# Expert weights laid out in 4 KB runs instead of 8 KB, and the flip of the gated rows ahead of the copy of the scatter's places

## The chip, the cores and the metric

The kernel runs on one core of a Trainium2 chip, alone. The metric is the device time of one execution in microseconds (us); what counts is its median over several runs.

## What is computed

One step of a one-layer decoder: a mixer (gated DeltaNet and Mamba-2 heads), a layer norm, and a mixture of experts (MoE) with a second layer norm. The change touches the MoE alone. There each of 1,088 tokens picks 2 of 32 experts; an expert is three weight matrices of 2 MB, in fp32:

```python
def block(args):
    tok, e = args
    xb = h[tok]
    return (jax.nn.silu(xb @ w1[e]) * (xb @ w3[e])) @ w2[e]
```

and the outputs of both experts, times their gates, are added into the token's row.

## The kernel before

The program runs in stages, with a barrier of all engines between them. The mixer takes the first 850 us. Then comes the router stage (L2303 to L2462), which ranks the tokens by expert; the expert stage (L2480 to L2713); and the last stage, a layer norm of nine tiles (L2735 on).

**Blocks.** The sorted tokens form blocks of up to 96 rows, each block with one expert. Here there are 33 blocks, numbered 0 to 32. A block needs six pieces of weights of 1 MB each: four of w1 and w3 together (`w13`, pieces a to d) and two of w2 (`w2`, pieces a and b). SBUF holds three sets of six.

**SyncE** (SP) issues all weight pieces, 198 in number, on one hardware DMA queue. The first 18 go out in the router stage (L2309, L2311), with nothing to wait for. In the expert stage a piece of block n (L2498 for w13, L2501 for w2) is issued when TensorE has used up the same piece of block n - 3 (semaphores `e_up`, `e_out`). SP takes them strictly in the order written. In memory a piece is now 128 rows of 8 KB, one row for each partition.

**TensorE** runs up(n), the products with w13 (L2583, 192 matmul records), then down(n-1), the products with w2 (L2599, 96 records), then up(n+1). up(n) waits piece by piece for w13 (`W`), down(n) for w2, for the transposed gated rows (`e_hT`) and for the eviction of the block before (`e_eo0` to `e_eo2`). The last down has lines of its own (L2621).

**VectorE**, in the loop over b: `x_flip(b+1)` transposes the gathered token rows (L2676), `take(b+2)` copies the places of the rows to be gathered (L2670), `gate(b)` makes the gated product (L2682, L2684), `mark(b-1)` copies the places and gates for the scatter (L2689, L2690) once the scatter before it has landed (`e_st`), and `h_flip(b)` transposes the gated rows (L2696) once down(b-1) is done (`e_out`).

**ScalarE** takes the tanh (L2637) and evicts down's result times the gates (L2644), after `mark` and after the scatter before.

**GpSimd** issues three gathers (L2551) and three accumulating scatters (L2558) for each block, as indirect DMAs on a software queue; their rows are 1 KB long. The weights' queue and this one are served by the same 16 DMA engines.

Of the kernel before, what the change touches and what calls it, by code (L numbers as in the profile page):

```python
# [13 lines left out]
P = 128  # L14
D = 1024
KT = D // P
# [15 lines left out]
E, EG, EPG = 32, 4, 8  # L32
DE = 512
BLK = 96
CG = 32
# [4 lines left out]
NSET = 3  # L40
UP_SET = E % NSET
# [84 lines left out]
def program(nc, a):  # L126
    ctx = ExitStack()
    with ctx:
# [23 lines left out]
        W = {n: nc.alloc_semaphore(name=n) for n in [f"w13{q}{s}" for q in "abcd" for s in range(NSET)] + [f"w2{h}{s}" for h in "ab" for s in range(NSET)]}  # L152
# [2100 lines left out]
        w13 = [[A(P, 2, 4, 2 * P) for _ in range(4)] for _ in range(NSET)]  # L2253
        w2 = [[A(P, 2, D) for _ in range(2)] for _ in range(NSET)]
# [48 lines left out]
        with nc.Block() as block:  # L2303
            @block.sync
            def _(e):
                e.dma_start(lnrow[:], a["ln_rows"][:, 2:4, :]).then_inc(S["r_in"], 16)
                for s in range(NSET):
                    for q in range(4):
                        e.dma_start(w13[s][q].rearrange("p k j n -> p (k j n)"), a["w13"][s, q]).then_inc(W["w13" + "abcd"[q] + str(s)], 16)  # L2309
                    for h in range(2):  # L2310
                        e.dma_start(w2[s][h].rearrange("p k n -> p (k n)"), a["w2"][s, h]).then_inc(W["w2" + "ab"[h] + str(s)], 16)  # L2311
                e.wait_ge(S["r_in"], 16)

            @block.scalar
# [154 lines left out]
        w13 = [[A(P, 2, 4, 2 * P) for _ in range(4)] for _ in range(NSET)]  # L2469
        w2 = [[A(P, 2, D) for _ in range(2)] for _ in range(NSET)]  # L2470
# [18 lines left out]
        with nc.Block() as block:  # L2489
            def last_block(e):  # L2490
                return e.value_load(table[0:1, 0:1], min_val=E, max_val=NBMAX - 1)

            @block.sync
            def _(e):
                last = last_block(e)

                def load13(q, s, src):
                    e.dma_start(w13[s][q].rearrange("p k j n -> p (k j n)"), src).then_inc(W["w13" + "abcd"[q] + str(s)], 16)  # L2498

                def load2(h, s, src):  # L2500
                    e.dma_start(w2[s][h].rearrange("p k n -> p (k n)"), src).then_inc(W["w2" + "ab"[h] + str(s)], 16)  # L2501

                def first_down(ex):
                    for h in range(2):
                        e.wait_ge(S["e_out"], 2 * (ex - NSET) + h + 1)
                        load2(h, ex % NSET, a["w2"][ex, h])

                for ex in range(NSET, E):
                    for q in range(4):
                        e.wait_ge(S["e_up"], 4 * (ex - NSET) + q + 1)  # L2510
                        load13(q, ex % NSET, a["w13"][ex, q])
                    if ex > NSET:
                        first_down(ex - 1)

                def of(t, b, lo, hi):
                    return e.value_load(t[0:1, bass.ds(b - E, 1)], min_val=lo, max_val=hi)

                def later13(q, ex):
                    load13(q, UP_SET, a["w13"][bass.ds(ex, 1), q].rearrange("x p m -> p (x m)"))

                def later2(h, s, ex):
                    load2(h, s, a["w2"][bass.ds(ex, 1), h].rearrange("x p m -> p (x m)"))

                with e.Fori(E, last + 1) as b:
                    up_free = of(free13, b, 1, 4 * NBMAX)
                    ex = of(source, e.snap(b + 1), 0, E - 1)
                    for q in range(4):
                        e.wait_ge(S["e_up"], up_free + q)
                        later13(q, ex)
                    down_free = of(free2, b, 1, 2 * NBMAX)  # L2530
                    before = of(source, b, 0, E - 1)
                    for h in range(2):
                        e.wait_ge(S["e_out"], down_free + h)
                        later2(h, DOWN_SET, before)
                ex_end = of(source, e.snap(last + 1), 0, E - 1)
                for h in range(2):
                    e.wait_ge(S["e_out"], 2 * (E - NSET) + h + 1)
                    later2(h, UP_SET, ex_end)
# [116 lines left out]
            @block.vector  # L2655
            def _(e):
                last = last_block(e)

                def place(n):
                    return e.value_load(order[0:1, bass.ds(n, 1)], min_val=0, max_val=NBMAX)  # L2660

                def column(t, at):
                    return t[:, :, bass.ds(at, 1)].rearrange("p r x -> p (r x)")

                def take(n, first=False):
                    at = place(n)
                    if not first:
                        e.wait_ge(S["e_x"], 48 * n)
                        e.wait_ge(S["e_xT"], n)
                    e.tensor_scalar(idx[:], column(slot, at), 1.0, None, ALU.mult).then_inc(S["e_idx"], 1)  # L2670

                def x_flip(n, first=False):
                    e.wait_ge(S["e_x"], 48 * n + 48)
                    if not first:
                        e.wait_ge(S["e_up"], 4 * n)
                    e.transpose(xgT.rearrange("p k (r b) -> p k r b", b=CG), xg.rearrange("p r (k b) -> p k r b", b=CG)).then_inc(S["e_xT"], 1)  # L2676

                def gate(n, first=False):
                    e.wait_ge(S["e_th"], n + 1)
                    if not first:  # L2680
                        e.wait_ge(S["e_hT"], n)
                    e.scalar_tensor_tensor(hm, th, 1.0, up_out[:, :, 0:P], ALU.add, ALU.mult).then_inc(S["e_s"], 1)  # L2682
                    e.wait_ge(S["e_s"], n + 1)
                    e.tensor_tensor(hm, hm, up_out[:, :, P:2 * P], ALU.mult).then_inc(S["e_hm"], 1)  # L2684

                def mark(n):
                    at = place(n)
                    e.wait_ge(S["e_st"], 48 * n + 16)
                    e.tensor_scalar(oidx[:], column(slot, at), 1.0, None, ALU.mult)  # L2689
                    e.tensor_scalar(gsel, column(sgate, at), 1.0, None, ALU.mult).then_inc(S["e_og"], 1)  # L2690

                def h_flip(n, first=False):
                    e.wait_ge(S["e_hm"], n + 1)
                    if not first:
                        e.wait_ge(S["e_out"], 2 * n)
                    e.transpose(hT.rearrange("p c (r b) -> p c r b", b=CG), hm.rearrange("p r (c b) -> p c r b", b=CG)).then_inc(S["e_hT"], 1)  # L2696

                take(0, first=True)
                x_flip(0, first=True)
                take(1)  # L2700
                x_flip(1)
                take(2)
                gate(0, first=True)
                h_flip(0, first=True)
                with e.Fori(1, last + 1) as b:
                    x_flip(e.snap(b + 1))
                    take(e.snap(b + 2))
                    gate(b)
                    mark(e.snap(b - 1))
                    h_flip(b)  # L2710
                at = place(last)
                e.tensor_scalar(tok_last[0:BLK], listed[0:BLK, 0, bass.ds(at, 1)], 1.0, None, ALU.mult)
                e.tensor_scalar(gsel_last[0:BLK], listed[0:BLK, 1, bass.ds(at, 1)], 1.0, None, ALU.mult).then_inc(S["e_og"], 1)  # L2713
# [141 lines left out]
def layouts(i):  # L2855

    f = {k: np.asarray(v) for k, v in i.items()}
    x = np.concatenate([f["x_sample"].reshape(TS, D), f["meta_tokens"], f["x_prompt"][0]], 0)
# [3 lines left out]
    def kp(m):  # L2862
        return m.reshape(-1, P, m.shape[1]).transpose(1, 0, 2)

    def rows(*v):
# [17 lines left out]
        "ln_rows": rows(f["ln1_g"][0], f["ln1_b"][0], f["ln2_g"][0], f["ln2_b"][0]),  # L2883
        "w_out": kp(f["w_out"][0]),
        "w_router": kp(np.concatenate([f["router_g"][0], f["router_e"][0]], 1)),
        "w13": np.stack([f["w1"][0], f["w3"][0]], 2).reshape(E, 4, 4, 2, CG, 2, 4, P).transpose(0, 2, 1, 4, 3, 6, 5, 7).reshape(E, 4, P, KT * 2 * P),
        "w2": f["w2"][0].reshape(E, 4, 2, 2, CG, D).transpose(0, 2, 1, 4, 3, 5).reshape(E, 2, P, -1),
        "state_gdn": f["state_gdn"][0].transpose(1, 2, 0, 3),
        "state_ssd": f["state_ssd"][0].reshape(SB, GH, 2, SP_, SN).transpose(1, 4, 0, 2, 3).reshape(GH, SN, SB, P),
    }  # L2890
# [24 lines left out]
```

## Time and profile before

| | |
|---|---|
| runs before | 1500.67 us median of 3 (1500.1 to 1501.69) |
| the profiled execution | 1500.76 us, of which the span is 1498.8 us |
| TensorE busy | 1391.8 us (93% of the span), mean granted clock 0.972 |
| DMA moved | 324.39 MB, of which the queue of SP 300.59 MB |
| router stage | about 852 to 885 us |
| expert stage | about 887 to 1455 us |
| last stage | about 1456 us to the end |

Times in the profile count from the start of the span. The expert stage is more than a third of the span. The profile shows for each slice how busy the 16 DMA engines were and how many GB/s they moved. A DMA's time to landing runs from its issue until the last of the 16 engines reports its share. A row of the timeline merges neighbouring instructions of one line, gives the start and the time from the first's start to the last's end, and, in brackets, the idle time before with what ended it.

### The profile page before, as it was taken

The numbers are of one execution on the slowest core, as the hardware profiler recorded it, in microseconds if no ns is written. First come the engines' busy times: TensorE is split into PE (matmuls) and PEld (weight loads), VectorE is DVE, ScalarE is ACT, GpSimd is POOL, SyncE is SP. The second block draws the span as 40 slices with busy tenths as digits, with TensorE's granted clock in tenths as the row PEclk, the third lists the DMA queues.
The fourth block names the chain that finished last, engine by engine and source line by source line (L and its number), as shares of the span: only waits on it lengthen the run. The fifth ranks groups of instructions, "written<-read, shape, count | busy, mean of one in ns | idle before, by whom it ended". The sixth has DMA issues, their size and how long they took to land. (4 is left out here: it accounts for less than half of the span.)

```text
span 1498.8 us, 33453 instructions
## 1 busy us (share of the span) xinstructions
PE 1391.8 (93%) x13775; PEld 978.2 (65%) x13775; DVE 669.8 (45%) x1337; ACT 309.7 (21%) x843; POOL 570.4 (38%) x453
## 2 busy tenths in 40 slices
PE   8999999989998999999999579999999989999864
PEld 4688888866676677888777345666666656666531
DVE  3756888833325557766666441211211211111117
ACT  1311010122103444444442100101001000100015
POOL 4212424312223325554333113444544544445435
PEclk9999999999998999999999879999999999999987
DMA  6343233353136132221321499999999999999935
GB/s 245 88 110 96 62 89 89 75 172 95 64 95 246 71 99 110 79 87 65 113 92 43 161 419 362 392 396 399 400 395 402 399 392 394 396 395 392 372 92 213
DMA packets 130611, 324.39 MB, mean 216 GB/s; under 512 B 48528, under 2 KB 86876, under 8 KB 103912
## 3 DMA queue, kind: packets, MB, share of 16 engines
q1 hardware_dynamic: 110440, 300.59, 53.3%
q0 software_dynamic: 18944, 18.27, 5.6%
q10 hardware_dynamic: 1152, 4.52, 0.8%
q8 instruction: 48, 0.79, 0.2%
q14 instruction: 27, 0.22, 0.1%
HBM read 284.08 MB, written 47.74 MB: 221 GB/s over the span
## 5 line engine op out<-in xcount | busy, mean ns | idle before, releaser
L2583 PE MATMUL bank<-sb_arena 128*32 128x256 f32 x6336 | 354.6, 383 | 11.7 <-DVE sb_arena L2684 5.7
L2583 PEld LDWEIGHTS bank<-sb_arena 128*32 128x32 f32 x6336 | 229.6, 111 | 130.9 <-issue 15.6
L507 PE MATMUL bank<-sb_arena 128*128 128x276 f32 x1008 | 235.0, 396 | 0.0
L2558 POOL DMA_INDIRECT d_acc<-sb_arena,sb_oidx x96 | 152.0, 1583 | 198.1 <-ACT sb_arena L2644 169.5
L507 PEld LDWEIGHTS bank<-sb_arena 128*128 128x128 f32 x1008 | 191.4, 190 | 43.6
L2599 PE MATMUL bank<-sb_arena 128*32 128x256 f32 x3072 | 173.1, 380 | 11.9 <-ACT sb_arena L2644 11.3
L2599 PEld LDWEIGHTS bank<-sb_arena 128*32 128x32 f32 x3072 | 110.2, 110 | 71.4 <-ACT sb_arena L2644 14.4
L2551 POOL DMA_INDIRECT sb_arena<-d_x,sb_idx x105 | 108.8, 1036 | 114.4 <-DVE sb_idx L2670 50.9
L2689 DVE TENSOR_SCALAR sb_oidx<-sb_slot 128x3 int32 x32 | 5.6, 174 | 299.1 <-DMA d_acc<-sb_arena,sb_oidx 298.7
L2644 ACT ACTIVATE sb_arena<-bank,sb_arena 128x256 f32<-128x256 f32 x96 | 38.5, 472 | 415.6 <-DVE sb_arena L2690 410.9
L1267 PE MATMUL bank<-sb_arena 128*128 128x512 f32 (+1 forms) x256 | 119.8, 597 | 0.0
L2676 DVE STREAM_TRANSPOSE sb_arena<-sb_arena 128x768 f32<-128x768 f32 x34 | 33.3, 979 | 141.8 <-PE bank L2583 72.6
L585 DVE SCALAR_TENSOR_TENSOR sb_arena<-sb_arena 128x1040 f32<-128x1040 f32 x60 | 94.5, 1575 | 2.1
L1036 PE MATMUL bank<-sb_arena 128*128 128x384 f32 (+1 forms) x256 | 85.4, 486 | 6.0 <-DVE sb_arena L1814 6.0
L2126 POOL TENSOR_TENSOR sb_arena<-sb_arena,sb_mask 128x512 f32<-128x512 f32 x48 | 65.7, 1374 | 32.5 <-PE bank L1148 20.2
L1036 PEld LDWEIGHTS bank<-sb_arena 128*128 128x128 f32 x256 | 48.0, 194 | 37.1 <-DVE sb_arena L1814 6.9
L2103 POOL TENSOR_TENSOR sb_arena<-sb_arena,sb_phalf 128x4 f32<-128x4 f32 (+1 forms) x9 | 9.1, 1010 | 162.5 <-DVE sb_arena L1742 162.5
L458 PE MATMUL bank<-sb_arena 128*128 128x368 f32 x192 | 62.9, 489 | 6.7 <-DMA sb_arena<-xT 6.7
L1267 PEld LDWEIGHTS bank<-sb_arena 128*128 128x128 f32 (+1 forms) x256 | 42.8, 184 | 37.3 <-issue 36.7
L380 ACT ACTIVATE sb_arena<-sb_arena 128x1104 f32<-128x1104 f32 x20 | 22.5, 1125 | 206.2 <-DVE sb_arena L586 206.1
L1553 ACT ACTIVATE sb_arena<-bank 128x256 f32<-128x256 f32 (+1 forms) x102 | 38.6, 379 | 124.1 <-PE bank L1148 121.5
L1884 DVE TENSOR_TENSOR sb_arena<-sb_arena,bank 128x256 f32<-128x256 f32 (+1 forms) x102 | 41.3, 413 | 46.5 <-PE bank L1170 31.0
(385 smaller groups left out, 1835.6 us busy)
## 6 DMA issues: line engine op xcount, KB each, us to landing
sb_arena<-w SPq DMA_DIRECT2D x198, 1024.0 KB, 28.9
sb_arena<-w_conv SPq DMA_DIRECT2D x28, 512.0 KB, 4.8
sb_arena<-d_conv SPq DMA_DIRECT2D x7, 1792.0 KB, 7.3
d_conv<-sb_arena SPq DMA_DIRECT2D x22, 512.0 KB, 3.3
sb_arena<-d_gam SPq DMA_DIRECT2D x8, 768.0 KB, 5.5
d_x<-sb_arena SPq DMA_DIRECT2D x9, 512.0 KB, 2.6
sb_arena<-xT ACTq DMA_DIRECT2D x8, 552.0 KB, 9.7
sb_arena<-w_out SPq DMA_DIRECT2D x8, 512.0 KB, 7.7
```

The lines of the kernel that those rows point to most:

```text
L458: last = e.matmul(bank[3 * r + s][:, 0:TN], wring[n % NV][:, k, :], xT[:, k, TN * s:TN * s + TN], start=(k == 0), stop=(k == KT - 1))
L507: last = e.matmul(bank[at + t][:, 0:HT // 2], weights[:, k, :], x[:, k, HT // 2 * t:HT // 2 * t + HT // 2], start=(k == 0), stop=(k == HK ...
L585: e.scalar_tensor_tensor(aP, raw[r][:, i:i + TP], convw[:, n, i:i + 1], aP, ALU.mult, ALU.add)
L1036: mm = e.matmul((D0, D1)[j % 2][:, 0:c1 - c0], gw[m % NSLOT][:, k, :], xT[:, k, c0:c1], start=(k == 0), stop=(k == KT - 1))
L1267: last = e.matmul((D0, D1)[half][0:m, :], mixT[:, k, 0:m], wo[:, k, half * 512:(half + 1) * 512], start=(k == 0), stop=(k == KT - 1))
L1553: e.activation(ys[0:n, h0:h0 + 2, 0:n], heads(bY)[0:n, 0:2, 0:n], ACT.Copy).then_inc(S[f"lv_ys{s}"], 1)
L1884: e.tensor_tensor(d, d, heads(bZ)[0:n, 0:2, 0:n], ALU.subtract).then_inc(S[f"lv_x{s}"], 1)
L2126: e.tensor_tensor(bt[level % 2][0:n, :, 0:n], at[0:n, :, 0:n], bc1(mk(i)[0:n, LV + level, 0:n], n, GH, n), ALU.mult).then_inc(S["lv_bt"], 1)
L2551: e.indirect_dma_start(xg[:, r, :], None, rows_in, bass.IndirectOffsetOnAxis(ap=idx[:, r:r + 1], axis=0), bounds_check=LAST_ROW, oob_is_er ...
L2558: e.indirect_dma_start(rows_out, bass.IndirectOffsetOnAxis(ap=oidx[:, r:r + 1], axis=0), eo[:, r, :], None, bounds_check=LAST_ROW, oob_is_ ...
L2583: mm = e.matmul(bank[UPB + r][j * CG:(j + 1) * CG, 0:2 * P], xgT[:, 2 * q + k, r * CG:(r + 1) * CG], w13[s][q][:, k, j, :], start=(q == 0 ...
L2599: mm = e.matmul(bank[OUT + r][j * CG:(j + 1) * CG, 0:256], hT[:, c, r * CG:(r + 1) * CG], w2[s][h][:, k, j * 256:(j + 1) * 256], start=(c ...
```

## The change

The host now writes each 1 MB piece as two slabs of 128 rows of 4 KB (512 KB each). A piece still fills 8 KB in a row in each partition, now from two runs of 4 KB that lie 512 KB apart in memory. And in VectorE's loop `h_flip(b)` now stands ahead of `mark(b-1)`.

```diff
                 for s in range(NSET):
                     for q in range(4):
-                        e.dma_start(w13[s][q].rearrange("p k j n -> p (k j n)"), a["w13"][s, q]).then_inc(W["w13" + "abcd"[q] + str(s)], 16)
+                        e.dma_start(w13[s][q].rearrange("p k j n -> p k (j n)"), a["w13"][s, q].rearrange("k p m -> p k m")).then_inc(W["w13" + "abcd"[q] + str(s)], 16)
...
                 def load2(h, s, src):
-                    e.dma_start(w2[s][h].rearrange("p k n -> p (k n)"), src).then_inc(W["w2" + "ab"[h] + str(s)], 16)
+                    e.dma_start(w2[s][h], src).then_inc(W["w2" + "ab"[h] + str(s)], 16)
...
                     gate(b)
+                    h_flip(b)
                     mark(e.snap(b - 1))
-                    h_flip(b)
...
-        "w13": np.stack([f["w1"][0], f["w3"][0]], 2).reshape(E, 4, 4, 2, CG, 2, 4, P).transpose(0, 2, 1, 4, 3, 6, 5, 7).reshape(E, 4, P, KT * 2 * P),
-        "w2": f["w2"][0].reshape(E, 4, 2, 2, CG, D).transpose(0, 2, 1, 4, 3, 5).reshape(E, 2, P, -1),
+        "w13": np.stack([f["w1"][0], f["w3"][0]], 2).reshape(E, 4, 4, 2, CG, 2, 4, P).transpose(0, 2, 3, 1, 4, 6, 5, 7).reshape(E, 4, 2, P, KT * P),
+        "w2": f["w2"][0].reshape(E, 4, 2, 2, CG, D).transpose(0, 2, 3, 1, 4, 5).reshape(E, 2, 2, P, D),
```

On VectorE, at the end of the loop over the blocks, the order is now as follows; `sb_arena<-sb_arena 128x384` is the flip of the gated rows, and `sb_order` the list from which `mark` reads its place.

```order
 L2682 SCALAR_TENSOR_TENSOR sb_arena<-sb_arena,bank 128x384
 L2684 TENSOR_TENSOR sb_arena<-sb_arena,bank 128x384
+L2695 REGISTER_ALU
+L2696 STREAM_TRANSPOSE sb_arena<-sb_arena 128x384
 L2660 ISA
 L2660 TENSOR_LOAD sb_order
```

```order
 L2690 REGISTER_ALU
 L2690 TENSOR_SCALAR sb_arena<-sb_sgate 128x3
-L2695 REGISTER_ALU
-L2696 STREAM_TRANSPOSE sb_arena<-sb_arena 128x384
 L2705 ISA
 L2705 COMPARE_AND_BRANCH
```

The transpose has moved from the last place in the loop to the place right behind the gated product; the copies of the places and gates now end the loop.

On SP's queue, in the router stage, the rows of the weights read so; `128x2x1024` means 128 partitions with two runs of 1,024 numbers.

```order
-L2309 DMA sb_arena<-w 128x2048 x4
-L2311 DMA sb_arena<-w 128x2048 x2
-L2309 DMA sb_arena<-w 128x2048 x4
-L2311 DMA sb_arena<-w 128x2048 x2
-L2309 DMA sb_arena<-w 128x2048 x4
-L2311 DMA sb_arena<-w 128x2048 x2
+L2309 DMA sb_arena<-w 128x2x1024 x4
+L2311 DMA sb_arena<-w 128x2x1024 x2
+L2309 DMA sb_arena<-w 128x2x1024 x4
+L2311 DMA sb_arena<-w 128x2x1024 x2
+L2309 DMA sb_arena<-w 128x2x1024 x4
+L2311 DMA sb_arena<-w 128x2x1024 x2
```

Nothing has moved on this queue: the same issues stand in the same order, each with twice the runs. The other engines' orders are unchanged.

## Rows read from the trace of the kernel before

**Rows 1.** The page, 40 equal slices of the span: DMA engines' GB/s.
```profile
GB/s 245 88 110 96 62 89 89 75 172 95 64 95 246 71 99 110 79 87 65 113 92 43 161 419 362 392 396 399 400 395 402 399 392 394 396 395 392 372 92 213
```

**Rows 2.** Busy time by stretch; last columns: granted clock, DMA share, GB/s.
```profile
862.00:880.00 18.00, 13.87 (x42) 8.39 (x43) 15.45 (x43) 0.00 (x0) 2.73 (x2) 0.78 1.01 423
922.00:1060.00 138.00, 138.00 (x2564) 86.58 (x2560) 26.40 (x60) 14.03 (x33) 65.84 (x51) 1.00 1.03 397
...
1461.00:1469.00 8.00, 8.00 (x18) 3.02 (x17) 3.54 (x7) 2.20 (x4) 0.58 (x1) 0.93 1.03 410
466.00:476.00 10.00, 7.19 (x58) 6.69 (x56) 9.90 (x19) 1.64 (x4) 9.45 (x8) 0.98 1.01 388
```

**Rows 3.** Timeline of TensorE: up(2), up(10), up(31) at its pieces.
```profile
929.58 10.55 PE L2583 MATMUL bank<-sb_arena 128*32 128x256 f32 x192
...
1053.90 10.55 PE L2583 MATMUL bank<-sb_arena 128*32 128x256 f32 x192
...
1400.83 2.79 PE L2583 MATMUL bank<-sb_arena 128*32 128x256 f32 x44
1407.07 9.87 PE L2583 MATMUL bank<-sb_arena 128*32 128x256 f32 x146 [3.45 <-issue]
```

**Rows 4.** Two weight pieces, the 73rd and the 192nd, from issue to landing.
```profile
L2498 SPq DMA_DIRECT2D sb_arena<-w x1: 328/328/328, 1046.4 to 1046.4; - x1
DMA to landing us min/median/max: 21.3/21.3/21.3
...
L2498 SPq DMA_DIRECT2D sb_arena<-w x1: 2684/2684/2684, 1389.9 to 1389.9; - x1
DMA to landing us min/median/max: 31.2/31.2/31.2
```

**Rows 5.** Timeline of TensorE's weight loads: down(29) on its second piece.
```profile
1398.14 2.32 PEld L2599 LDWEIGHTS bank<-sb_arena 128*32 128x32 f32 x48 [0.45 <-DMA sb_arena<-w]
```

**Rows 6.** Loads of 512 KB in 4 KB runs (L2746), issued at 1457.6 and 1460.6.
```profile
DMA to landing us min/median/max: 5.5/5.5/5.5
...
DMA to landing us min/median/max: 10.1/10.1/10.1
```

**Rows 7.** SP in the router stage: pieces 11 to 12 and 17 to 18.
```profile
857.75 5.15 SPq L2311 DMA_DIRECT2D sb_arena<-w  x2
...
872.18 4.32 SPq L2311 DMA_DIRECT2D sb_arena<-w  x2
```

**Rows 8.** Pieces 2 to 4 in the router stage, issue to landing.
```profile
L2309 SPq DMA_DIRECT2D sb_arena<-w x3: 424/446/711, 853.0 to 854.2; - x3
DMA to landing us min/median/max: 8.9/10.0/11.0
```

**Rows 9.** Timeline of SP in the mixer, behind eight loads of 512 KB and a load of short runs.
```profile
468.89 1.98 SPq L942 DMA_DIRECT2D o_sgdn<-sb_arena  x1
```

**Rows 10.** From the router stage into the expert stage, VectorE and TensorE.
```profile
884.52 0.33 DVE L2462 TENSOR_SCALAR sb_sgate<-bank 128x162 f32<-128x162 f32 x1
...
888.04 0.17 DVE L2670 TENSOR_SCALAR sb_idx<-sb_slot 128x3 int32 x1 [3.20 <-issue]
...
899.34 11.98 PE L2583 MATMUL bank<-sb_arena 128*32 128x256 f32 x192 [2.57 <-DVE sb_arena L2676]
```

**Rows 11.** Who waited for whom, 900 to 1420 us: VectorE for the scatters.
```profile
DVE sb_oidx L2689 <- DMA d_acc<-sb_arena,sb_oidx: 287.6, 29, 11.9
```

**Rows 12.** End of the expert stage: last marks, flip, eviction and down.
```profile
1432.32 5.55 PE L2599 MATMUL bank<-sb_arena 128*32 128x256 f32 x94
...
1438.94 0.17 DVE L2689 TENSOR_SCALAR sb_oidx<-sb_slot 128x3 int32 x1 [3.77 <-DMA d_acc<-sb_arena,sb_oidx]
...
1439.19 0.58 DVE L2696 STREAM_TRANSPOSE sb_arena<-sb_arena 128x384 f32<-128x384 f32 x1
1439.40 1.20 ACT L2644 ACTIVATE sb_arena<-bank,sb_arena 128x256 f32<-128x256 f32 x3 [6.17 <-DVE sb_arena L2690]
1439.82 7.11 PE L2621 MATMUL bank<-sb_arena 128*96 128x512 f32 x16 [1.95 <-DVE sb_arena L2696]
```

More of the change, by code:

```diff
@@ L2308, in _ @@
                     for q in range(4):
-                        e.dma_start(w13[s][q].rearrange("p k j n -> p (k j n)"), a["w13"][s, q]).then_inc(W["w13" + "abcd"[q] + str(s)], 16)
+                        e.dma_start(w13[s][q].rearrange("p k j n -> p k (j n)"), a["w13"][s, q].rearrange("k p m -> p k m")).then_inc(W["w13" + "abcd"[q] + str(s)], 16)
                     for h in range(2):
-                        e.dma_start(w2[s][h].rearrange("p k n -> p (k n)"), a["w2"][s, h]).then_inc(W["w2" + "ab"[h] + str(s)], 16)
+                        e.dma_start(w2[s][h], a["w2"][s, h].rearrange("k p m -> p k m")).then_inc(W["w2" + "ab"[h] + str(s)], 16)
                 e.wait_ge(S["r_in"], 16)
@@ L2497, in load13 @@
                 def load13(q, s, src):
-                    e.dma_start(w13[s][q].rearrange("p k j n -> p (k j n)"), src).then_inc(W["w13" + "abcd"[q] + str(s)], 16)
+                    e.dma_start(w13[s][q].rearrange("p k j n -> p k (j n)"), src).then_inc(W["w13" + "abcd"[q] + str(s)], 16)
                 def load2(h, s, src):
-                    e.dma_start(w2[s][h].rearrange("p k n -> p (k n)"), src).then_inc(W["w2" + "ab"[h] + str(s)], 16)
+                    e.dma_start(w2[s][h], src).then_inc(W["w2" + "ab"[h] + str(s)], 16)
                 def first_down(ex):
@@ L2505, in first_down @@
                         e.wait_ge(S["e_out"], 2 * (ex - NSET) + h + 1)
-                        load2(h, ex % NSET, a["w2"][ex, h])
+                        load2(h, ex % NSET, a["w2"][ex, h].rearrange("k p m -> p k m"))
                 for ex in range(NSET, E):
@@ L2510, in _ @@
                         e.wait_ge(S["e_up"], 4 * (ex - NSET) + q + 1)
-                        load13(q, ex % NSET, a["w13"][ex, q])
+                        load13(q, ex % NSET, a["w13"][ex, q].rearrange("k p m -> p k m"))
                     if ex > NSET:
@@ L2518, in later13 @@
                 def later13(q, ex):
-                    load13(q, UP_SET, a["w13"][bass.ds(ex, 1), q].rearrange("x p m -> p (x m)"))
+                    load13(q, UP_SET, a["w13"][bass.ds(ex, 1), q].rearrange("x k p m -> p (x k) m"))
                 def later2(h, s, ex):
-                    load2(h, s, a["w2"][bass.ds(ex, 1), h].rearrange("x p m -> p (x m)"))
+                    load2(h, s, a["w2"][bass.ds(ex, 1), h].rearrange("x k p m -> p (x k) m"))
                 with e.Fori(E, last + 1) as b:
```

## The prediction

> **What bounds the kernel now.** I read the page's slices first, since the change touches only weight loads and one order on VectorE. From the 23rd slice to the 38th, 825 us on, the DMA engines move 362 to 419 GB/s, and before that rarely over 110 [rows 1]: one third of the kernel lives at the limit of its transfers. Next the stretches: 423 GB/s while nothing but weights moves, 397 in the expert stage with gathers and scatters among them [rows 2]. TensorE is busy all through its first blocks, and up(2) to up(10) start 15.54 us apart (124.32 us over 8) [rows 3].
>
> So is it TensorE or the weights? The landings decide it. The 73rd piece lands at 1046.4 + 21.3 = 1067.7 us, the 192nd at 1389.9 + 31.2 = 1421.1 [rows 4]: 353.4 us for 119 pieces, 2.97 us for a piece and 17.8 for a block. TensorE needs 15.54. It lives on the lead of the 18 pieces loaded in the router stage, loses 2.3 us of it per block, and catches up with the weights by the end: down(29) waits 0.45 us for its second piece [rows 5]. That piece is the 184th, as fourteen of the 198 are issued after it, so 166 pieces after the prefetch stand ahead of TensorE there. From then on up(31), after a stall of 3.45 us inside it that the profile puts down to issue, runs close behind the landings [rows 3]. TensorE could be at up(31) at 929.6 + 29 x 15.54 = 1380.2 us and is there at 1400.8. Its smaller stalls in between cost nothing: whatever they lose, the weights would have taken. The bound of the expert stage is how fast the DMA engines drain the pieces, beginning from when the stage starts.
>
> VectorE waits 287.6 us over 29 blocks for scatters to land before `mark` [rows 11], and the eviction and a later down hang on it. That chain looks like the bound, but it only fills time up to the landings.
>
> **The runs of 4 KB.** No bytes are added; 128 x 198 = 25,344 runs of 8 KB become 50,688 of 4 KB. What a piece then takes is seen twice. The last stage reads 4 KB runs that lie one behind the other, at 410 GB/s against 423 for 8 KB [rows 2]; that is 2.56 us for 1.049 MB against 2.48. Between the third of these loads (1457.6 + 5.5 = 1463.1 us) and the ninth (1460.6 + 10.1 = 1470.7) lie 7.6 us for six of 512 KB, 1.27 each and 2.54 for 1 MB [rows 6]. I take 0.065 us more per piece, the middle of 0.05 and 0.08. Over 166 pieces: **+10.8 us**. It isn't hidden by anything, as the engines have no gap in this stretch. The bounds: 0, if the mixed traffic has slack between its packets, and +36 us, by a load of 4 KB runs 32 KB apart, beside other traffic, at 388 GB/s [rows 2] (2.70 us, 0.22 more). I take the consecutive runs since each slab is just that.
>
> The Trainium skill, "DMA: Bandwidth & Descriptors", section "Why small descriptors are slow (HBM only)", has a fixed overhead of about 3 cycles per packet beside one for each 32 bytes. By it a piece would cost 131/128 against 259/256, 1.2% more, which I estimate at 5 us in all; the rows say 3%, and I go by them.
>
> **The queue of SP.** In the router stage SP issues ten pieces without a stop and is held at the eleventh, at 857.75 [rows 7]. It is done with the 18th at 872.18 + 4.32 = 876.5 us. Piece 2 lands at 853.0 + 8.9 = 861.9 [rows 8], and at 2.48 us each the 8th at 876.8: ten to eleven are in the queue. If the queue counts runs rather than DMAs, five will fit. That it does is suggested by a place in the mixer where SP is held 1.98 us with fewer DMAs pending, one of them with four runs per partition [rows 9]. The 18th then goes out as the 13th lands, at 861.9 + 11 x 2.55 = 890.0, or half a piece sooner: 889. Today SP's end hides behind VectorE, which ends the stage at 884.52 + 0.33 = 884.85 [rows 10]; with that cover gone SP ends it 4.2 us later. What is late next: the first copy of places (888.04), the first gathers, up(0) at 899.34 [rows 10], and with up(0) the first piece that may be reloaded. The gathers may win back 0.7 us, as they now wait behind packets of half the length. **+3.5 us**, with bounds 0 (the queue counts DMAs) and +5. In the expert stage itself the shorter queue costs nothing: SP is held longer, but five pieces are still 15 us of work for the slowest engine.
>
> **The flip ahead of the mark.** No instruction is added. `h_flip(b)` waits for down(b-1), and so does the eviction behind `mark`; both are past when the scatter lands, as long as `mark` is what waits longest [rows 11]. The flip (0.58 us) then runs in that wait; where the scatter lands first, `mark` stands behind the flip and the eviction comes some 0.9 us later, with a down still a whole up away. I cost it at 0 in the loop; without that cover it would be at most 31 x 0.9 = 28 us, but the landings of the weights cover it too. At the end it shows: the last flip at 1439.19 comes after a mark at 1438.94, though down(31) ended at 1432.32 + 5.55 = 1437.87 [rows 12]. Flipped at once, it frees the last down at about 1438.6 in place of 1439.82, and the last scatters and the stage's end follow that down: **-1.2 us** (bounds -1.3 and 0).
>
> **Sum.** 1500.8 (the profiled execution, 0.1 over the median of its runs) + 10.8 + 3.5 - 1.2 = 1513.9, so 1514 us.
>
> **Rivals.**
> - *The queue counts DMAs*: no shift of the start, the rest as above. 1500.8 + 10.8 - 1.2 = 1510.4. For it: the mixer's row is one place with traffic of several kinds. Own chance 0.2.
> - *Only the queue bites*: the run length costs nothing in mixed traffic, where 16 engines show a share of 1.03, that is packets that overlap [rows 2]. 1500.8 + 3.5 - 1.2 = 1503.1. Chance 0.07.
> - *Nothing bites*: both hidden, 1499.6 to 1501. Chance 0.08.
> - *Faster, through the gathers and scatters*: the two queues take turns on an engine, and a 1 KB row now waits for at most 8 KB. Mixed in, they press the stream from 423 to 397 GB/s [rows 2], 6%. If shorter weight packets won back half of that, the 496 us from 904 to 1400 would shrink by 15: about 1486. The floor is TensorE's, 20.6 us under now, 1480. It decides from the point at which a piece lands in under 2.97 us. Against it: 6 x 2.48 = 14.9 us of weights and the gathers' and scatters' own rows already explain a block's 17.8 without lost turns. Chance 0.12.
> - *Two slabs in step*: the halves of a piece lie exactly 512 KB apart. If the memory served such pairs at half the rate, each piece would cost 2.48 us more, +412 us: 1913. No load of before steps by 512 KB; against it stands that only two runs, not 128, are so related. Chance 0.03. The Trainium skill, same page, "Latency and other measured facts", has HBM copies at 207 GB/s per direction with rows 512 KiB apart and 103 with 4 MiB, so by it a step of 512 KiB is near the full rate, and the rival would be out; no run here shows either.
>
> **From these to the numbers.** The main case, both terms, has 0.5, and its own range is 1509 to 1519. The range of 8 in 10 takes in the queue that counts DMAs, the free run length and the case where nothing bites, so it goes from 1500 down at the one end to 1519 at the other; it leaves out the faster case, the pairs in step and the tails. A change of 0.2%, 3 us, is about what a measurement of this kernel can tell. Slower: 0.5 + 0.2 + 0.03 and half of the 0.07 = 0.77. Same: 0.08 and some of the rest, 0.1. Faster: 0.13.
>
> **What would show it.** The stretch of pure weights in the router stage at 410 GB/s in place of 423. SP busy with its 18 pieces until about 889 us, and VectorE's first copy at 892 in place of 888. Landings 3.03 us apart in place of 2.97. TensorE waiting for weights from about block 20 on, since nothing else holds it up to that point, and stalls behind the eviction gone. The last flip right behind down(31). I am wrong if the router stage ends where it did, or if the interval of landings falls: then turns of the two queues matter more than the length of a run.

## The result, and the profile after

The changed kernel takes **1514.74 us** (median of 4 runs, 1513.76 to 1518.45); the kernel before took 1501.18 beside it (4 runs, 1500.1 to 1504.1). The ratio is 1.0092, with a 95% interval of 1.0069 to 1.0114: slower by 13.6 us. The profiled execution of the changed kernel took 1513.76 us, its span 1511.8, at a mean granted clock of 0.974.

Here is the same line of the page as in [rows 1], of the kernel after.

```profile
GB/s 243 91 112 88 61 99 77 75 200 69 63 98 243 65 98 112 112 83 82 97 55 71 242 369 363 389 383 392 387 383 390 380 378 384 380 383 384 380 112 209
```

In the expert stage the engines moved 392 to 402 GB/s in most slices of before, and move 378 to 392 now, and for longer. The stretches tell by how much; the columns are as in [rows 2]. First the weights alone in the router stage, then a stretch with gathers and scatters early and one late in the expert stage, then the last stage's loads.

```profile
862.00:880.00 18.00, 14.32 (x78) 8.87 (x76) 15.24 (x44) 0.00 (x0) 2.73 (x2) 0.85 1.02 408
922.00:1060.00 138.00, 137.82 (x2518) 110.86 (x2512) 27.55 (x63) 15.27 (x36) 65.92 (x51) 1.00 1.04 387
1140.00:1400.00 260.00, 244.71 (x4299) 155.44 (x4295) 45.90 (x105) 25.44 (x60) 117.05 (x90) 1.00 1.04 382
1474.00:1482.00 8.00, 8.00 (x17) 2.94 (x17) 3.56 (x7) 2.22 (x4) 0.58 (x1) 0.93 1.02 405
```

Weights alone went from 423 to 408 GB/s, the mixed stretch from 397 to 387, at the same share of busy engines or a higher one. The last row is of loads that the change does not touch: 410 before, 405 now. So a reading of 8 us of this view is good to about 1%.

TensorE, as in [rows 3] and [rows 5]: up(0), up(2), up(10), the first and the last down that wait for weights, and up(31).

```profile
899.07 11.71 PE L2583 MATMUL bank<-sb_arena 128*32 128x256 f32 x192 [2.48 <-DVE sb_arena L2676]
...
929.64 10.76 PE L2583 MATMUL bank<-sb_arena 128*32 128x256 f32 x189
...
1056.35 10.72 PE L2583 MATMUL bank<-sb_arena 128*32 128x256 f32 x189
...
1245.76 2.80 PE L2599 MATMUL bank<-sb_arena 128*32 128x256 f32 x48 [0.94 <-DMA sb_arena<-w]
1249.20 2.80 PE L2599 MATMUL bank<-sb_arena 128*32 128x256 f32 x48 [0.65 <-DMA sb_arena<-w]
...
1409.03 2.80 PE L2599 MATMUL bank<-sb_arena 128*32 128x256 f32 x48 [0.93 <-DMA sb_arena<-w]
1412.45 2.80 PE L2599 MATMUL bank<-sb_arena 128*32 128x256 f32 x48 [0.62 <-DMA sb_arena<-w]
1415.10 2.78 PE L2583 MATMUL bank<-sb_arena 128*32 128x256 f32 x44
1421.22 9.47 PE L2583 MATMUL bank<-sb_arena 128*32 128x256 f32 x146 [3.34 <-issue]
```

up(0) starts within 0.3 us of the moment of before, up(31) 14.3 us later. TensorE's first wait for weights stands at down(20), and from there on one in every block. Who waited for whom between 900 and 1420 us (engine, line, releaser; total us, times, longest), first TensorE, then what VectorE's `mark` (L2689) waited for:

```profile
PE bank L2599 <- DMA sb_arena<-w: 13.6, 17, 1.2
PE bank L2583 <- DVE sb_arena L2684: 2.6, 1, 2.6
PE bank L2599 <- issue: 0.9, 1, 0.9
...
DVE sb_oidx L2689 <- issue: 10.6, 30, 0.4
```

Two things are gone: `mark`'s waits for scatters, 287.6 us over 29 blocks before [rows 11], and TensorE's waits for the eviction behind it, which this row of the kernel before shows:

```profile
PE bank L2599 <- ACT sb_arena L2644: 11.3, 15, 1.9
```

Both edits have a part in the first. The kernel with the 4 KB runs alone and VectorE's old order (e1 below) still has these waits, much shorter:

```profile
DVE sb_oidx L2689 <- DMA d_acc<-sb_arena,sb_oidx: 46.6, 29, 2.7
```

The rest went since `mark` now stands behind a flip that waits for the down before it, and the scatter has landed by then. The change did win there. It won nothing of the time, since the weights took it all.

The stage change, as in [rows 7] and [rows 10]: SP's issues, then VectorE.

```profile
853.85 9.39 SPq L2309 DMA_DIRECT2D sb_arena<-w  x4
863.28 5.86 SPq L2311 DMA_DIRECT2D sb_arena<-w  x2
869.19 10.77 SPq L2309 DMA_DIRECT2D sb_arena<-w  x4
879.99 5.19 SPq L2311 DMA_DIRECT2D sb_arena<-w  x2
```
```profile
880.57 0.33 DVE L2462 TENSOR_SCALAR sb_sgate<-bank 128x162 f32<-128x162 f32 x1
888.31 0.17 DVE L2670 TENSOR_SCALAR sb_idx<-sb_slot 128x3 int32 x1 [7.41 <-issue]
```

SP ends its issues at 885.2 us, after VectorE (880.9); before, VectorE ended the stage. In this execution the router stage began at 849.13 us and in that of before at 852.12. The mixer ahead of it is the same code, and over the profiles of this study it ended between 849.1 and 852.9 us. So the moments of the stages are compared from the router stage's start (SP's first issue in it). All numbers are single profiled executions.

| us from the router stage's start | SP done | VectorE done | first copy of places | up(0) | up(31) | last stage |
|---|---|---|---|---|---|---|
| before | 24.4 | 32.7 | 35.9 | 47.2 | 548.7 | 604.3 |
| after | 36.1 | 31.8 | 39.2 | 49.9 | 566.0 | 620.2 |
| e1_runs_only | 36.0 | 30.5 | 39.1 | 49.8 | 566.7 | 622.8 |
| e2_flip_only | 24.5 | 32.8 | 36.0 | 47.2 | 550.6 | 603.2 |
| e3_prefetch_8k | 24.5 | 30.5 | 33.7 | 44.8 | 560.8 | 613.6 |
| e4_gap_64b | 36.1 | 32.9 | 39.5 | 50.1 | 565.9 | 620.2 |
| e5_runs_2k | 43.2 | 31.8 | 46.3 | 56.7 | 593.7 | 649.7 |
| e6_prefetch_4k | 35.9 | 32.8 | 39.0 | 49.7 | 552.0 | 607.6 |

The end of the expert stage, as in [rows 12]:

```profile
1446.45 5.53 PE L2599 MATMUL bank<-sb_arena 128*32 128x256 f32 x93
...
1452.02 0.58 DVE L2696 STREAM_TRANSPOSE sb_arena<-sb_arena 128x384 f32<-128x384 f32 x1 [2.75 <-PE bank L2599]
...
1452.94 0.17 DVE L2689 TENSOR_SCALAR sb_oidx<-sb_slot 128x3 int32 x1 [0.35 <-issue]
```

The flip follows down(31) at once, and `mark` comes behind it and waits for nothing.

### The profile page after: what moved, and what is told of

Its sections match the earlier page's. It is cut to its first block and busy times, and to the rows that moved or that the text cites. A ratio compares the mean times of both kernels' runs of the same rounds, so it can differ in the third digit from the quotient of the medians.

```text
span 1511.8 us, 33453 instructions
## 1 busy us (share of the span) xinstructions
PE 1402.2 (93%) x13775; PEld 1014.9 (67%) x13775; DVE 671.1 (44%) x1337; ACT 311.2 (21%) x843; POOL 570.2 (38%) x453
## 5 line engine op out<-in xcount | busy, mean ns | idle before, releaser
L2583 PE MATMUL bank<-sb_arena 128*32 128x256 f32 x6336 | 371.2, 381 | 11.4 <-issue 3.3
L2583 PEld LDWEIGHTS bank<-sb_arena 128*32 128x32 f32 x6336 | 256.0, 110 | 117.7 <-issue 28.0
L2599 PE MATMUL bank<-sb_arena 128*32 128x256 f32 x3072 | 181.1, 380 | 14.6 <-DMA sb_arena<-w 13.6
L2599 PEld LDWEIGHTS bank<-sb_arena 128*32 128x32 f32 x3072 | 128.8, 110 | 59.0 <-issue 14.3
L2637 ACT ACTIVATE sb_arena<-bank 128x384 f32<-128x384 f32 x33 | 16.2, 491 | 329.5 <-PE bank L2583 329.5
L2696 DVE STREAM_TRANSPOSE sb_arena<-sb_arena 128x384 f32<-128x384 f32 x33 | 19.1, 578 | 107.8 <-PE bank L2599 88.5
## 6 DMA issues: line engine op xcount, KB each, us to landing
sb_arena<-xT ACTq DMA_DIRECT2D x8, 552.0 KB, 9.4
```

Source lines behind the costliest of these rows:

```text
L2583: mm = e.matmul(bank[UPB + r][j * CG:(j + 1) * CG, 0:2 * P], xgT[:, 2 * q + k, r * CG:(r + 1) * CG], w13[s][q][:, k, j, :], start=(q == 0 ...
L2599: mm = e.matmul(bank[OUT + r][j * CG:(j + 1) * CG, 0:256], hT[:, c, r * CG:(r + 1) * CG], w2[s][h][:, k, j * 256:(j + 1) * 256], start=(c ...
```

## The experiments

Ratios are to the kernel before, run beside each; its median was 1500.0 to 1500.1 us.

**The two edits apart.** `e1_runs_only` is the kernel after with VectorE's old order, `e2_flip_only` the kernel before with the new one.

```diff
                     gate(b)
-                    mark(e.snap(b - 1))
                     h_flip(b)
+                    mark(e.snap(b - 1))
```

> 4 KB runs, the old order on VectorE. Theory (the weights' stream sets the end, 0.065 to 0.08 us more per piece, and SP's queue takes half as many pieces): about 13 us over before, +15 with the tail's 1 us given back, so 1.009 to 1.010 times before. Rival (the flip's new place costs something in the loop): clearly less than that, 1.002 to 1.006, with the rest seen in the kernel that only moves the flip.

> 8 KB runs, the flip ahead of the mark. Theory: the loop is covered by the weights, the last down starts about 1.2 us sooner, so -1.2 us, 0.999 times before, and TensorE reaches block 31 bound by the weights as before. Rival (mark behind the flip delays evictions): +3 us or more, with longer waits of TensorE behind the eviction.

Measured: e1 1513.91 us, ratio 1.0089 [1.0070, 1.0107]; e2 1498.63 us (12 runs), 0.9987 [0.9973, 1.0000]. The runs of 4 KB make the whole loss. The flip alone is worth about 1.4 us by the medians, at the edge of what can be told; on top of the 4 KB runs the medians don't show it, as e1 and after agree within their intervals.

**The start of the stage.** `e3_prefetch_8k` is the kernel after, but the 18 pieces of the router stage come from arrays in the old layout; `e6_prefetch_4k` is the kernel before with only these 18 in 4 KB runs.

```diff
-                        e.dma_start(w13[s][q].rearrange("p k j n -> p k (j n)"), a["w13"][s, q].rearrange("k p m -> p k m")).then_inc(W["w13" + "abcd"[q] + str(s)], 16)
+                        e.dma_start(w13[s][q].rearrange("p k j n -> p (k j n)"), a["w13p"][s, q]).then_inc(W["w13" + "abcd"[q] + str(s)], 16)
```

> The changed kernel, but the 18 pieces loaded in the router stage keep their 8 KB runs. Theory (the queue counts runs): SP is done with them some 24 us after its first issue, VectorE ends the stage again, up(0) starts about 3 us sooner than in the changed kernel, and the time is 3 to 4 us under it, 1.006 to 1.007 times before. Rival (the queue counts DMAs, and the start's shift has another cause): no change against the changed kernel, 1.009.

> The kernel before with 4 KB runs in the 18 pieces of the router stage alone. Theory (SP's queue counts runs): SP busy with them for 36 us, the first copy of places 3 us later, up(0) to up(31) in the 501 us of before: +3 us, 1.002. Rival (the stage's end is hidden, or made good later): 1.000.

Measured: e3 1512.49 us, 1.0084 [1.0067, 1.0101]; e6 1503.95 us (11 runs), 1.0019 [1.0009, 1.0029]. By the medians e3 is 2.3 us under after, less than the 3 to 4 expected, and its interval overlaps that of after; e6 is slower than its baseline by 3.8 us in the medians and by 2.9 in the ratio (1.4 to 4.4). The traces are plain. SP's last two issues, VectorE's last instruction of the stage and its first copy of places, in e6:

```profile
882.48 5.66 SPq L2311 DMA_DIRECT2D sb_arena<-w2p  x2
```
```profile
884.67 0.33 DVE L2462 TENSOR_SCALAR sb_sgate<-bank 128x162 f32<-128x162 f32 x1
891.26 0.17 DVE L2670 TENSOR_SCALAR sb_idx<-sb_slot 128x3 int32 x1 [6.26 <-issue]
```

and in e3:

```profile
872.47 4.31 SPq L2311 DMA_DIRECT2D sb_arena<-w2p  x2
```
```profile
882.45 0.33 DVE L2462 TENSOR_SCALAR sb_sgate<-bank 128x162 f32<-128x162 f32 x1
885.95 0.17 DVE L2670 TENSOR_SCALAR sb_idx<-sb_slot 128x3 int32 x1 [3.17 <-issue]
```

With 4 KB runs the copy follows 3.1 us behind SP's end (888.14), with 8 KB runs 3.2 us behind VectorE's (882.78). Whichever ends last ends the stage. e3's up(0) is 5.1 us sooner than that of after. Of these, 2.4 stand also against before, which has the same prefetch: e3's VectorE ended the stage's work at 30.5 us in place of 32.7, which the same code does in one execution and not in another (e1 has 30.5 too). The other 2.7 are the queue's.

**The distance between the halves.** `e4_gap_64b` is the kernel after, with a partition's two runs 64 bytes apart in place of 512 KB.

```diff
-        "w2": f["w2"][0].reshape(E, 4, 2, 2, CG, D).transpose(0, 2, 3, 1, 4, 5).reshape(E, 2, 2, P, D),
+        "w2": np.pad(f["w2"][0].reshape(E, 4, 2, 2, CG, D).transpose(0, 2, 1, 4, 3, 5).reshape(E, 2, P, 2, D), [(0, 0)] * 4 + [(0, 16)]),
```

> The changed kernel with both 4 KB runs of a partition next to each other in memory, with 64 bytes between them, in place of 512 KB apart. Theory (the number of runs costs, not where they lie): as the changed kernel, 1.009. Rival (the distance of 512 KB costs): near before plus the queue's 3 us, 1.002.

Measured: 1514.86 us, 1.0095 [1.0078, 1.0112], the time of after. Its weights alone move at this rate:

```profile
862.00:880.00 18.00, 13.89 (x40) 8.37 (x41) 15.47 (x41) 0.00 (x0) 2.73 (x2) 0.78 1.03 410
```

The distance costs nothing that can be measured; the number of runs is what counts.

**Twice the suspected cost.** `e5_runs_2k`: four slabs with runs of 2 KB.

```diff
-                    e.dma_start(w2[s][h], src).then_inc(W["w2" + "ab"[h] + str(s)], 16)
+                    e.dma_start(w2[s][h].rearrange("p k (c m) -> p (k c) m", c=2), src).then_inc(W["w2" + "ab"[h] + str(s)], 16)
```

> The changed kernel with four slabs of 2 KB runs to a piece. Theory (each run costs the engine a fixed time; 8 more runs per engine and piece cost 0.087 us in the profile of 4 KB): 16 more runs cost 0.17 us more per piece, +29 us over 166 pieces, and the queue holds only two or three pieces, which delays the router stage's end by another 5 us or so: 1545 to 1550, 1.030 to 1.034 times before. Rival (only the step from 8 to 4 KB costs, or a piece has a fixed price for being split): 1512 to 1520.

Measured: 1543.4 us, 1.0277 [1.0259, 1.0296], 1.6 us under the expected range: the runs cost less than expected (21.1 us from up(0) to up(31) in place of 29), the start more (6.8 us at up(0) in place of 5). Its stretches, and its first copy of places:

```profile
862.00:880.00 18.00, 14.89 (x56) 9.04 (x54) 15.42 (x43) 0.00 (x0) 2.73 (x2) 0.82 1.05 386
1140.00:1400.00 260.00, 232.29 (x4005) 130.76 (x3995) 42.41 (x97) 23.69 (x56) 110.04 (x84) 1.00 1.06 366
```
```profile
896.80 0.17 DVE L2670 TENSOR_SCALAR sb_idx<-sb_slot 128x3 int32 x1 [14.55 <-issue]
```

Both terms grow with the number of runs. From up(0) to up(31) it takes 537.1 us, after 516.0, before 501.5. An engine serves 8 runs of 8 KB for a piece. Eight more cost 14.5/166 = 0.087 us per piece, 11 ns a run; the next sixteen 21.1/166 = 0.127 us, 8 ns a run. The weights alone say the same: 2.48, 2.57 and 2.72 us for a piece at 423, 408 and 386 GB/s.

**The other way.** If runs cost, longer ones should win. `e7_runs_16k` (with the flip ahead of the mark) joins two pieces into one DMA of 2 MB in runs of 16 KB; SP, and TensorE, then wait for both halves together. `e8_w13_16k` does so for `w13` alone.

```diff
-                    for q in range(4):
-                        e.wait_ge(S["e_up"], 4 * (ex - NSET) + q + 1)
-                        load13(q, ex % NSET, a["w13"][ex, q])
+                    for q in (0, 2):
+                        e.wait_ge(S["e_up"], 4 * (ex - NSET) + q + 2)
+                        load13(q, ex % NSET, a["w13"][ex, q // 2])
```

> The other way: the flip first, and all weights in runs of 16 KB, two pieces to a DMA of 2 MB (w13 in two, w2 in one), each waited for as a whole. Theory (fixed time per run): 4 fewer runs per engine and MB give back half of what 4 KB costs, some 0.04 us per MB, -7 us in the stream and -1 by the flip, less up to 2.5 us for waiting for 2 MB at a time: 1493 to 1498, 0.995 to 0.998. Rival (at 8 KB the engines are at their limit): 1499 to 1503, 1.000.

> As the 16 KB kernel, for w13 alone (two thirds of the bytes); w2 stays at 8 KB in two pieces. Theory: two thirds of the gain with less waiting: 1494 to 1498. Rival: 1499 to 1501.

Measured: e7 1562.72 us, 1.0402 [1.0380, 1.0424]; e8 1542.87 us, 1.0276 [1.0253, 1.0299]. I had expected a gain from both; e7 is the slowest kernel of the study, and e8 is level with e5. The weights alone move faster, as expected; the expert stage does not:

```profile
862.00:880.00 18.00, 14.95 (x54) 9.12 (x54) 15.41 (x42) 0.00 (x0) 2.73 (x2) 0.80 1.00 426
1140.00:1400.00 260.00, 228.01 (x4002) 179.86 (x3996) 42.85 (x98) 22.93 (x56) 110.06 (x84) 0.95 0.97 366
```

The share is 0.97 where it was 1.04, and TensorE has no wait for weights left between 900 and 1420 us: it isn't the weights that bound. The waits name what does (L2611 is down, L2656 the eviction, L2701 and L2702 `mark` in this kernel's numbering).

```profile
ACT sb_arena L2656 <- DVE sb_arena L2702: 352.8, 24, 22.3
DVE sb_oidx L2701 <- DMA d_acc<-sb_arena,sb_oidx: 191.4, 20, 16.3
...
PE bank L2611 <- ACT sb_arena L2656: 53.8, 14, 8.0
```

TensorE waits for the eviction, that for `mark`, and `mark` up to 16.3 us for a scatter. The waits cost more than themselves. Behind the seven that last over 4 us, down takes 6.8 to 7.5 us in place of 5.4, 12.3 us in all, as here:

```profile
1244.98 6.84 PE L2611 MATMUL bank<-sb_arena 128*32 128x256 f32 x96 [8.02 <-ACT sb_arena L2656]
```

TensorE had stood idle for 8.02 us; from 1245 to 1248 us the granted clock is 0.51, close to the lower of its two levels (1.2 of 2.4 GHz), and from 1248 to 1251 us it is 1.00 again.

**Run or pair?** e7 changed two things: the run, and the pairing of pieces. `e9_pairs_8k` keeps the pairing and goes back to 8 KB runs.

```diff
-                    e.dma_start(down_pair[s].rearrange("p a k n -> p (a k n)"), src).then_inc(W["w2a" + str(s)], 16)
+                    e.dma_start(down_pair[s].rearrange("p a k n -> p a (k n)"), src).then_inc(W["w2a" + str(s)], 16)
```

> The 16 KB kernel's way of loading and waiting (two pieces to a DMA of 2 MB, waited for as a whole), but in runs of 8 KB. Theory A (the 16 KB kernel is slow because the scatters' 1 KB rows take turns with runs of 16 KB, so that scatters land late and TensorE waits behind the eviction): most of the 62 us go, 1498 to 1506 us, with waits of TensorE behind the eviction as small as before. Theory B (it is slow because 2 MB are released and awaited at a time): still 1540 us or more.

Measured: 1507.09 us (10 runs), 1.0040 [1.0022, 1.0058], 1.1 us over the range of theory A and far under that of theory B. Two of the rows again:

```profile
DVE sb_oidx L2701 <- DMA d_acc<-sb_arena,sb_oidx: 223.7, 28, 9.8
...
PE bank L2611 <- ACT sb_arena L2656: 13.7, 20, 1.6
```

So 55.6 of e7's 62.6 us belong to the run's length and 7 to the pairing together with the flip. TensorE's wait behind the eviction falls from 53.8 to 13.7 us (11.3 in before); with the 12.3 us of slow downs that makes 52 of the 55.6. The sum over `mark`'s waits is larger in the faster kernel, since that counts also what is covered. What counts is how long a block's last scatter takes, from the end of its issue until `mark` goes on. One pair each of e1 (4 KB), e9 (8 KB) and e7 (16 KB), the last scatter and the `mark` behind it:

```profile
1018.71 1.57 POOL L2558 DMA_INDIRECT d_acc<-sb_arena,sb_oidx  x1 [0.30 <-issue]
1026.38 0.17 DVE L2689 TENSOR_SCALAR sb_oidx<-sb_slot 128x3 int32 x1 [1.74 <-DMA d_acc<-sb_arena,sb_oidx]
```
```profile
1123.54 1.58 POOL L2570 DMA_INDIRECT d_acc<-sb_arena,sb_oidx  x1 [0.30 <-issue]
1134.62 0.17 DVE L2701 TENSOR_SCALAR sb_oidx<-sb_slot 128x3 int32 x1 [8.75 <-DMA d_acc<-sb_arena,sb_oidx]
```
```profile
1126.83 1.56 POOL L2570 DMA_INDIRECT d_acc<-sb_arena,sb_oidx  x1 [0.30 <-issue]
1143.84 0.17 DVE L2701 TENSOR_SCALAR sb_oidx<-sb_slot 128x3 int32 x1 [8.46 <-DMA d_acc<-sb_arena,sb_oidx]
```

These are 6.1, 9.5 and 15.5 us. Over all blocks in which `mark` waits for the scatter, the medians are 6.1 us in e1, 9.3 in before, 9.6 in e9, and 15.5 in e7. Before and e9 have the same runs, in DMAs of 1 and of 2 MB, and nearly the same time; e9 and e7 have the same DMAs and different runs, and different times. So a scatter's 1 KB rows stand in line with the weights' runs on each engine, and the time in line goes by the run.

The Trainium skill, "DMA: Bandwidth & Descriptors", section "Queues, rings and completion order", has an engine take turns between its queues, at packet granularity, with about 9 to 17 descriptors in a packet. That turns are taken agrees with these runs: a scatter of before lands some 9 us after its issue, while a weight piece issued at 1046.4 us takes 21.3 [rows 4]. By packets of so many runs, e7 (8 of 16 KB for an engine in a DMA) and e9 (16 of 8 KB) would hold a scatter up for about the same bytes, and they differ: 15.5 against 9.6 us for a scatter, and 55.6 us in all. Here the length of the single run matters, and the measurement decides.

The two kernels also settle what SP's queue counts. Of nine DMAs in the router stage, this is the issue of the sixth in e9, and then that of the ninth in e7:

```profile
856.24 3.90 SPq L2318 DMA_DIRECT2D sb_arena<-w  x1
```
```profile
855.55 0.44 SPq L2318 DMA_DIRECT2D sb_arena<-w  x1
```

e9 is held at its sixth DMA of 2 MB, once 5 x 16 = 80 runs have been issued for each engine; before was held at its eleventh of 1 MB [rows 7], after 10 x 8 = 80. e7 issues all nine of its DMAs, 72 runs for each engine and 18 MB, without a stop. So the queue counts neither DMAs nor bytes.

## Why the prediction was right, and where not

The median came out at 1514.7 us for 1514 predicted. The mechanism holds, but the sum came out closer than its terms, and that is in part luck: one term was a quarter too small, another a little too large. From the table: the start +2.7 us, up(0) to up(31) +14.5, from there to the last stage -1.3, the last stage +0.1, together 16.0, where 13.1 were forecast; the mixer was 3.0 us shorter in this execution, which leaves the 13.0 between the two profiled executions. The medians are 13.6 apart, or 14.7 by the 1500.0 us of the 17 later runs of before. Single executions can't say which of 13.6 and 16.0 is nearer.

- **The bound.** Right. TensorE waited for weights from down(20) on, as forecast ("from about block 20"), and the stalls behind the eviction went.
- **The runs of 4 KB: +10.8 predicted, +14.5 measured.** This is the term that was mis-sized. The other executions bear it out: from up(0) to up(31) it takes 515.8 to 516.9 us in the four kernels with 4 KB runs in the expert stage, and 501.5 to 503.4 in the three with single pieces in 8 KB runs, so 12.4 to 15.4 us. The step took 0.065 us per piece, "the middle of 0.05 and 0.08"; the piece cost 0.087 on average over the 166. Of the two readings the larger was the better one: the weights alone now take 2.57 us a piece, 0.09 more. Between them I had averaged where nothing spoke for the smaller, which came from six loads with times to landing rounded to 0.1 us, and both readings of 4 KB came from stretches of some 8 us, good to 1% where the effect was 3%. The Trainium skill's three cycles per packet ("DMA: Bandwidth & Descriptors", "Why small descriptors are slow (HBM only)") had given an estimate of 5 us; the measured 14.5 are nearly three times that, and the rows of before already pointed that way.
- **The landing interval: 3.03 us predicted in place of 2.97.** It looks as if it held late: down(20) starts its second half at 1249.20 and down(29) at 1412.45, 54 pieces later, 3.02 each. But the 2.97 of before was an average. There the 130th piece, which down(20) needs, was issued at 1203.8 us and landed 32.0 us later, at 1235.8, and the 184th at 1398.1: 3.01 each over the same 54. So late a piece cost 0.02 us more, 0.9 us in all, and the other 13.7 of the 14.6 us by which down(29) is later after up(0) than in before [rows 5, 10] fell on the 112 pieces ahead, 0.12 each. A part of that is the order of the traffic: up to the 130th piece the gathers' and scatters' queue moved 11.4 MB in after and 10.5 in before, and over the last 54 pieces 5.3 and 5.9. At 395 GB/s I estimate 2.3 us of the early cost and -1.5 of the late one for it. Why a piece still cost more early than late is open.
- **The queue of SP: +3.5 predicted, +2.7 measured.** The chain is as forecast, each link a little shorter. SP was done 36.1 us after the stage's start (predicted 889 less 852.1, 36.9), the first copy came 3.3 us later than before (4.2 predicted), and the gathers won back 0.5 us of it (0.7 predicted). e6 shows the term alone, 2.5 us at up(0). SP needed 24.4, 36.1 and 43.2 us for the same 18 DMAs in 8, 4 and 2 KB runs: the queue counts runs, and e9 against e7 says the same. That rules out the rival in which it counts DMAs.
- **The flip: -1.2 predicted.** The profile has -1.3 between up(31) and the last stage, though e1, without the flip, shows +0.4 there, so the flip's own part is nearer -1.7. Alone (e2) it gave -1.4 us in the medians, with an interval from -4 to 0. That it costs nothing in the loop is not shown to the microsecond: up(0) to up(31) takes 1.9 us longer in e2 than in before, and 0.9 less in after than in e1, each in one execution. What is out is a cost near the 28 us named as the upper end.
- **Faster, through the gathers and scatters.** The mechanism is real: `mark`'s waits for scatters are 287.6 us with 8 KB runs and 46.6 with 4 KB in the same order (e1), and a scatter lands in 6.1 us in place of 9.3. It bought nothing, since at 8 KB these waits lay under the weights; I had argued that from the landings [rows 4], and e7 shows from which side it does decide, when runs grow to 16 KB. The forecast's condition, a piece in under 2.97 us, was the right test: it took 3.02 over the last 54.
- **Two slabs in step**: out by e4, 1514.86 against 1514.74 us. **Nothing bites** and **only the queue bites**: out by e1, 13.9 us over before, where e6 with the queue's term alone is 3.8 over.

What I had not forecast is TensorE's pace while nothing holds it: up(2) to up(10) 15.84 us apart in place of 15.54 [rows 3], with no wait shown that explains it. It cost nothing, since the weights rule, and its cause is open.

No kernel of the study beats before by more than the measurement can tell; the best is e2, the flip alone, at 0.9987.

## What to carry to other kernels

Where a stage is bound by the drain of the DMA engines, count the runs as well as the bytes: here 8 to 11 ns for each run on each engine, and the depth of the issuing queue in runs. A shorter run does free the small transfers that share the engines, so ask first whether those are the bound; the longest run is not the best one either, since at 16 KB they became it. And when a term rests on a stretch that is good to 1%, an effect of 3% is known to a third of itself: write the range of the term so, and compare executions stage by stage, since an untouched stage can differ by the size of a term.

## What the runs showed of the hardware that I had not expected

- Runs of 16 KB: 426 GB/s alone (423 at 8 KB), but 1562.7 us against 1507.1 for the kernel with the same DMAs in 8 KB runs.
- Two runs of a partition 512 KB apart or 64 bytes apart: 1514.7 and 1514.9 us.
- A block's last scatter, 1 KB rows beside the weights, took 6.1 us to land with weights in 4 KB runs, 9.3 to 9.6 in 8 KB and 15.5 in 16 KB.
- SP was held once it had issued 80 runs for each engine, as ten DMAs of 1 MB or as five of 2 MB in 8 KB runs; nine of 2 MB in 16 KB runs, 72 runs for each engine, did not hold it.
- The mixer's end varied by 3.8 us and VectorE's end of the router stage by 2.4 us between executions of the same code.
